# A fourth staging buffer for the short convolution's output units, and the last branch tile made hi/lo inside the lead

**Trace summary.** How to read it: one execution, slowest core, us unless ns; L and a number is a source line. 1 busy time by engine, 2 the same in 40 slices (tenths; PEclk the granted TensorE clock), 3 DMA queues, 4 the chain that set the end, 5 groups by cost and what they waited for, 6 DMA issues and landing times.

```text
span 1692.3 us, 31902 instructions
## 1 busy us (share of the span) xinstructions
PE 1668.8 (99%) x11840; PEld 1565.3 (92%) x11840; DVE 1126.7 (67%) x1563; ACT 578.3 (34%) x1037; POOL 1249.5 (74%) x1345
## 2 busy tenths in 40 slices
PE   7999999999999999999999999999999999999999
PEld 7999999999999999999998888898889998889887
DVE  7965758485666687767359657484846666887751
ACT  5423333342333424323135233333324334233320
POOL 7764848385888787878867748484858996989874
PEclk9999999999999999999999999999999999999999
DMA  4432212222222233322532322231322232233234
GB/s 156 146 99 63 93 63 91 67 83 92 94 88 87 87 101 101 115 89 74 195 122 80 108 63 95 72 99 60 89 93 86 88 98 98 91 112 98 90 109 155
DMA packets 50295, 164.50 MB, mean 97 GB/s; under 512 B 6144, under 2 KB 7552, under 8 KB 50176
## 3 DMA queue, kind: packets, MB, share of 16 engines
q1 hardware_dynamic: 42192, 146.56, 27.1%
q10 hardware_dynamic: 8032, 17.00, 2.9%
HBM read 152.21 MB, written 10.81 MB: 96 GB/s over the span
## 4 chain that ended last, share of the span: by engine, by line
PE 79%; DVE 10%; POOL 4%; DMA 3%; issue 3%; ACT 1%; SPq 0%; DVEq 0%; ACTq 0%; POOLq 0%
PE slots L626 63%; PE slots L899 5%; PE slots L691 3%; PE slots L725 3%; DVE weight_sums L1804 2%; DMA w_raw<-w_units 2%; POOL w_lo L489 2%; PE slots L787 2%; POOL w_lo L563 2%; PE slots L709 1%; DVE early L1530 1%; POOL w_hi L484 1%; DVE early L1545 1%; PE slots L660 1%; ACT w_hi L1274 1%
## 5 line engine op out<-in xcount | busy, mean ns | idle before, releaser
L489 POOL TENSOR_TENSOR w_lo<-w_raw,w_hi 128x256 fp32r<-128x256 f32 x860 | 754.1, 906 | 17.9
L484 POOL TENSOR_SCALAR w_hi<-w_raw 128x1024 fp32r<-128x1024 f32 x215 | 259.1, 1205 | 230.6 <-PE slots L626 195.3
L626 PE MATMUL slots<-h_hi,w_hi 128*128 128x264 f32 (+1 forms) x1680 | 405.3, 308 | 0.7 <-DVE sc_pad L1658 0.7
L626 PE MATMUL slots<-h_lo,w_hi 128*128 128x264 f32 (+1 forms) x1680 | 399.8, 305 | 0.0
L626 PE MATMUL slots<-h_hi,w_lo 128*128 128x264 f32 (+1 forms) x1680 | 399.5, 304 | 0.0
L626 PEld LDWEIGHTS slots<-h_hi,w_hi 128*128 128x128 f32 x1680 | 270.9, 188 | 14.7 <-issue 1.6
L626 PEld LDWEIGHTS slots<-h_hi,w_lo 128*128 128x128 f32 x1680 | 270.1, 188 | 12.9
L626 PEld LDWEIGHTS slots<-h_lo,w_hi 128*128 128x128 f32 x1680 | 270.3, 188 | 12.1
L626 PE MATMUL slots<-branch_hi,w_hi 128*128 128x264 f32 (+1 forms) x552 | 144.1, 320 | 17.8 <-DVE branch_lo L1375 9.1
L626 PE MATMUL slots<-branch_lo,w_hi 128*128 128x264 f32 (+1 forms) x552 | 141.8, 316 | 0.0
L626 PE MATMUL slots<-branch_hi,w_lo 128*128 128x264 f32 (+1 forms) x552 | 141.6, 316 | 0.0
(11 more groups left out here) (276 smaller groups left out, 3713.4 us busy)
## 6 DMA issues: line engine op xcount, KB each, us to landing
w_raw<-w_units SPq DMA_DIRECT2D x251, 512.0 KB, 3.5
stream<-sc_acc ACTq DMA_DIRECT2D x16, 264.0 KB, 2.1
sc_back<-stream SPq DMA_DIRECT2D x8, 528.0 KB, 3.5
x_old<-stream SPq DMA_DIRECT2D x16, 264.0 KB, 4.7
stream<-residual_or_merged ACTq DMA_DIRECT2D x16, 264.0 KB, 3.3
ab_raw<-w_units SPq DMA_DIRECT2D x8, 512.0 KB, 4.1
residual_or_merged<-xt ACTq DMA_DIRECT2D x4, 528.0 KB, 7.5
stream<-xt ACTq DMA_DIRECT2D x1, 2112.0 KB, 9.6
```

Source lines behind the costliest of these rows:

```text
L484: pool.tensor_scalar(hi, raw, 1.0, 1.0, ALU.mult, ALU.mult).then_inc(sem("hi_part"), 1)
L489: op = pool.tensor_tensor(lo[:, cols], raw[:, cols], hi[:, cols].bitcast(F32), ALU.subtract)
L626: mm = pe.matmul(out[:, a_, 0:t1 - t0], w(k), x(k)[:, t0:t1], start=(n == 0), stop=(n == 3 * ks - 1))
```

**Timings so far.**

| What | Value |
| --- | --- |
| Median of three runs | 1694.24 us |
| The profiled execution | 1694.07 us |
| Its span in the trace | 1692.3 us |
| TensorE's granted clock, mean | 0.999 of full speed |
| PE busy | 1668.8 us, 99% of the span |
| POOL busy | 1249.5 us, 74% |
| DVE busy | 1126.7 us, 67% |
| ACT busy | 578.3 us, 34% |
| HBM traffic | 96 GB/s over the span |

**Computes.**

```python
h = rms_norm(x, norm_g)
z = h @ w_in
y_rnn = (rg_lru(x_rnn, ...) * jax.nn.silu(g_rnn)) @ rg_out
y_sc = (sc_b * causal_depthwise_conv(sc_c * x_sc, sc_conv_w) * jax.nn.silu(g_sc)) @ sc_out
y_att = (mla(c_q, c_kv, k_rope, ...) * jax.nn.silu(g_att)) @ mla_out
gates = jax.nn.sigmoid(gate_logits + gate_b.reshape(-1)).reshape(b_, t_, N_BRANCH, D_MODEL)
merged = gates[:, :, 0] * y_rnn + gates[:, :, 1] * y_sc + gates[:, :, 2] * y_att
return x + merged @ w_out
```

**Change tried.** MS gets a fourth staging buffer, `w_raw3`, for y1. It takes the bytes of the two `spare` tiles, which are laid out in a scope of their own so that the buffer can share them. The loads of y0 and y1 of a turn each wait for the split of the same unit of the turn before (in turn 0 both for the split of the last unit of MR). `branch_lower(3)` moves on POOL from between the two splits of MS turn 0 into the lead of MS's first pair (q = 5, p = 8), ahead of its third block. `branch_upper(3)` moves on ACT from behind `open_pair(7)` to ahead of its `open_gates`.

```diff
-BUFFERS = {"MR": (0, 1, 2, 0, 1, 2), "MS": (0, 1, 2, 2)}
+BUFFERS = {"MR": (0, 1, 2, 0, 1, 2), "MS": (0, 1, 2, 3)}
...
-        spare = [sb(f"spare{n}", [P, T]) for n in range(2)]
+        with ExitStack() as behind:
+            spare = [sb(f"spare{n}", [P, T], F32, behind) for n in range(2)]
+        w_raw3 = sb("w_raw3", [P, 2 * T])
...
-                w_raw += [sb("w_raw2", [P, UNIT], F32, back)]
+                w_raw += [sb("w_raw2", [P, UNIT], F32, back), w_raw3[:, 0:UNIT]]
...
-                    load("MS", l, i, 2, ("MS", l, i - 1, 3) if i else ("MR", l, 3, 5))
-                    load("MS", l, i, 3, ("MS", l, i, 2))
+                    load("MS", l, i, 2, ("MS", l, i - 1, 2) if i else ("MR", l, 3, 5))
+                    load("MS", l, i, 3, ("MS", l, i - 1, 3) if i else ("MR", l, 3, 5))
...
                     for n in range(4):
+                        if q + PLAIN == 8 and n == 2:
+                            branch_lower(3)
                         pool.wait_ge(*at("lead_hi", l, q, n + 1))
...
                     split_unit("MS", l, i, 2)
-                    if i == 0:
-                        branch_lower(3)
                     split_unit("MS", l, i, 3)
...
                         lead_upper(q + 1, 0)
                         lead_upper(q + 1, 1)
+                    if p == 7:
+                        branch_upper(3)
                     open_gates(q)
...
-                    if p % 2:
+                    if p % 2 and p < 7:
                         branch_upper(p // 2)
```

**Predicted.** PE, busy for 99% of the span, was taken as the bound, losing 9.62 us to waits in MS. 1694.07 less 9.62, plus 0.5 for the branch pair, gave 1684.95; with 0.17 for the median, 1685.1 us (range 1683.8 to 1689.0).

**After the run.** The kernel now needs 0.58% less time.

| | Before | After |
| --- | --- | --- |
| Median of 5 runs each, taken together | 1694.19 us (1692.84 to 1695.64) | 1684.67 us (1683.66 to 1685.16) |
| Ratio of the runs, 95% interval | | 0.9942 (0.9928 to 0.9957) |
| The profiled execution | 1694.07 us | 1684.07 us |
| Its span | 1692.3 us | 1682.3 us |
| TensorE's granted clock, mean | 0.999 | 0.999 |

The change is faster by 0.58% (0.43 to 0.72); the interval is clear of no change. The forecast was 1685.1 us.

What follows compares the result with a forecast made beforehand.

Steps and rivals of the forecast that it cites:

- The price of the waits: PE's seven waits at y1 in MS, priced by its pace without waits: 9.62 us won, 8.0 as lower end.
- The fourth buffer: Loads in MS: y0 and y1 come a turn ahead, the pair 4.64 us earlier; POOL's transfer waits go, PE bounds.
- the moved waits: Rival, chance 0.07: later turns of MS keep their waits, only turn 0's gains of 2.26 + 1.89 stay: 1690.4 us.
- The branch pair on POOL: Lo parts of the branch tile, ahead of the lead's third block: 3.03 us by the median, from 2.64 to 3.65.
- The estimate of 3.35 us: Branch pair on POOL by the skill's port rule: 2.64 + 0.71 us, as DVE's `merge` runs beside it.
- The stall behind it: MS turn 0: lead's third block 0.6 us late; PE loses nothing in layer 0, about 0.5 us in layer 1.
- The branch pair on ACT: Hi parts in ACT's wait ahead of the gates (4.09, 4.21 us): end about 3 us ahead, cost nothing.
- The sum: Whole program: 1694.07 less 9.62 for the waits, plus 0.5 for the branch pair, 1684.95 us for the profiled execution.
- POOL as the bound: Rival, chance 0.03: DVE's weight sums block POOL's splits in MS, a turn takes 24.7 us, 17 us lost: 1711.
- The larger transition: Rival, chance 0.10: turn 0's branch pair takes 3.65 us and splits slow, costing some 3.3 us, not 0.5: 1687.9.

Runs made afterwards that it cites:

- e3: Kernel before, still three buffers, with the next pair's loads ahead of y1's in SP's order: 1687.78 us, ratio 0.9958.
- e9: Kernel before, three buffers, with the next pair's loads ahead of y1's and the last branch tile made in the lead: 1685.94 us, ratio 0.9944.
- e7: Changed kernel with the last branch tile's lo parts made for only 16 of 528 tokens: 1685.21 us, ratio 0.9940.
- e10: The unaltered change run again, on the same chip as e9: 1685.09 us, ratio 0.9936.
- e2: Kernel before with only the last branch tile's parts moved as in the change, no fourth buffer: 1695.79 us, ratio 1.0009.
- e6: Changed kernel with four more POOL instructions between the splits of y0 and y1 in turns 1 to 3 of MS: 1685.10 us, ratio 0.9943.
- e1: Kernel before with the fourth buffer and earlier loads alone, branch parts left where they stood: 1687.05 us, ratio 0.9955.

**Why the prediction was right.**

- **The price of the waits.** Forecast 2.26 + 1.53 = 3.79 us in layer 0 and 1.89 + 3.94 = 5.83 in layer 1. Measured in MS: 3.8 and 5.9, the latter after 0.1 for the stall below. To price the waits by PE's pace in MR, and not by their list (8.0), was the step that made the number: turns of 21.90 and 21.04 us were forecast, and 21.94 and 21.03 came.
- **The fourth buffer.** POOL's waits for transfers went, as forecast, and PE became the bound of every turn. The reason given was only half of it. The text followed one wait, of turn 0, to y1's transfer, and gave the pair's earlier start as a by-product; e3 and e9 show that in the later turns the pair's place behind y0's split was what counted, and the chain of before shows the ring closed, at 22.56 us a round. So the argument against the moved waits, "nothing that PE waits for hangs on the pair's transfer alone", was wrong for the chain before the change. Since the change cuts both, the sum didn't depend on it; that was luck.
- **The branch pair on POOL: the right price for a wrong reason.** "I take 3.03: the shortest ran while DVE was idle, which it isn't here" was the step that failed. The pair took 2.61 or 2.62 us in both layers and in both profiles, as short as with DVE idle, beside a busy DVE. But the two blocks behind it paid: 726.31 + 2.34 - 724.45 = 4.20 us, against 728.28 - 724.49 = 3.79 before and 3.80 in e7. The pair and that 0.4 make 3.0 us, so the price forecast for POOL was right by luck. By the Trainium skill ("SBUF — State Buffer", Who interferes with whom) whoever issues first holds the shared port for its whole instruction and the other blocks. The traces agree, and the loser changes from one instruction to the next: the pair started first and kept its 2.62 us, DVE's add behind it took 1.32 us in place of 0.71, and POOL's third block, which began while that add still ran (to 725.05), took 1.89 in place of 1.43. The estimate of 3.35 us was too high.
- **The stall behind it: right in size, smaller in the first profile.** In layer 0 the fourth block was ready 0.5 us later for PE (4.19 us behind the start of the products, in place of 3.68), where 0.6 was forecast, and PE lost nothing, as forecast. In layer 1 the forecast stall of 0.5 us at the fourth product was 0.1 in the first profile (9.99 against 9.88) and 0.5 in e10 (10.37). It was worked out from where POOL stood before the change, and e10 has POOL there, while the first profile has it 0.4 us further ahead. The place and the size were right; that the first profile came out below them was luck, and its cause stays open.
- **The branch pair on ACT.** It fitted into the wait: the gates still wait 3.01 and 2.72 us for DVE after it, where they had waited 4.09 and 4.21; about 3 was forecast.
- **The sum.** 1684.07 us for the profiled execution against 1684.95: 0.4 of the difference is the smaller stall, 0.2 the waits, and 0.3 lies outside MS.
- **The rivals.** Moved waits: none at the products (e2 shows the mechanism, where the pair still has to wait for y0's split). POOL as the bound: 19.3 and 19.8 us of a turn, and e6 has room for 3.7 more. The larger transition: it needed a pair of 3.65 us; in the lead it took 2.62, and between the splits 3.06 and 3.52 (e1).

**What to carry to other kernels.**

When an engine waits at one place in every turn of a loop, follow the chain of waits through a whole turn: if it closes on itself, the length of that ring against the bound engine's turn is the loss, and the place where the wait is seen tells little. Such a ring can be cut by a buffer or by the order of the loads (e3 got 7.4 of 9.7 us by the order alone, e9 8.0 with the side work moved as well, without more memory), and the gains of two cuts don't add. Put side work where its engine already waits, and look for the turn with the least slack: here the first. Look at the granted clock of the stretch before a length is called the price of an edit (e2).

**What was not expected of the hardware.**

- A branch pair of POOL's keeps its shortest time (2.62 us, alone 2.61) when it starts ahead of DVE's two-input add. Then the add takes 1.32 us (layer 0) and 1.35 (layer 1) in place of 0.71 and 0.69, and POOL's next block 1.89 in place of 1.43. A pair that ran while DVE made weight sums took 3.06 and 3.52.
- The granted clock fell to 0.50 for 3.41 us in MS of e2, behind a wait of PE of 1.91 us; a wait of 2.10 us in the kernel before had no such stretch behind it.
- A unit of 512 KB took a median of 3.7 us from issue to landing in the change, against 4.6 before, over the same stretch (725 to 770 us) of layer 0. Before, three loads went out within 0.9 us of one another (733.00, 733.37 and 733.84); in the change one or two did. That this is the reason is not shown by a run of its own.

The transfers of that stretch, before (out<-in, engine, operation and count, KB each, median us to landing):

```profile
w_raw<-w_units SPq DMA_DIRECT2D x8, 512.0 KB, 4.6
```

After:

```profile
w_raw<-w_units SPq DMA_DIRECT2D x10, 512.0 KB, 3.7
```
